# RMS norms of a two-layer hybrid encoder: inverse root by exponential and logarithm on ScalarE

**Profile.** One profiled execution on the slowest core, in us unless ns is written; L12 is line 12 of the kernel. 1 busy time (PEld: TensorE's weight loads), 2 busy tenths in 40 slices (PEclk: granted clock), 3 DMA queues, 4 the chain that ended last, 5 costly groups with the idle time before them and its releaser, 6 DMA issues.

```text
span 3117.3 us, 37173 instructions; the slowest of 8 cores (3095.5 to 3117.3 us)
## 1 busy us (share of the span) xinstructions
PE 2613.1 (84%) x12405; PEld 1192.5 (38%) x12405; DVE 1687.0 (54%) x2144; ACT 1179.5 (38%) x1634; POOL 236.6 (8%) x410
## 2 busy tenths in 40 slices
PE   4756758947999899988979779749999999999996
PEld 2422324523443343433434334414433444444443
DVE  4654625645577655556365646555577654244243
ACT  2232325524655523233322454516665323133121
POOL 1101100110000010000000000100000000000000
PEclk7988879968999999998999889869999999999997
DMA  6857577451322245353453764452231353334454
GB/s 205 261 174 207 174 157 153 117 128 47 69 42 60 62 72 143 62 110 59 97 124 66 194 142 110 123 127 33 60 72 33 86 116 83 63 66 81 95 104 112
DMA packets 174906, 334.43 MB, mean 107 GB/s; under 512 B 42680, under 2 KB 95744, under 8 KB 168576
## 3 DMA queue, kind: packets, MB, share of 16 engines
q0 software_dynamic: 62272, 175.93, 28.8%
q1 hardware_dynamic: 112448, 156.12, 17.2%
HBM read 373.56 MB, written 75.60 MB: 144 GB/s over the span
## 4 chain that ended last, share of the span: by engine, by line
PE 61%; DVE 13%; ACT 8%; DMA 7%; issue 6%; SPq 3%; POOLq 1%; DVEq 1%; ACTq 0%; POOL 0%
PE ps L791 14%; PE ps L805 11%; PE ps L662 10%; PE ps L668 5%; PE ps L495 4%; PE ps L680 4%; PE ps L724 2%; PE ps L587 2%; DVE arena L1181 2%; DMA yscr<-arena 1%; ACT arena L1027 1%; DVE arena L1193 1%; ACT arena L841 1%; DMA arena<-adaw 1%; DVE arena L1281 1%
## 5 line engine op out<-in xcount | busy, mean ns | idle before, releaser
L662 PE MATMUL ps<-arena 128*128 128x512 bf16 x2048 | 488.5, 381 | 19.2 <-ACT arena L991 19.2
L805 PE MATMUL ps<-arena 128*128 128x512 bf16 x2048 | 461.8, 385 | 42.0 <-DVE arena L1600 41.2
L791 PE MATMUL ps<-arena 128*128 128x512 bf16 x2048 | 447.4, 379 | 16.2 <-DVE arena L1586 16.2
L1125 ACT ACTIVATE arena<-ps 128x512 f32<-128x512 f32 x256 | 153.4, 600 | 449.8 <-PE ps L791 440.9
L1586 DVE SCALAR_TENSOR_TENSOR arena<-ps,arena 128x512 bf16<-128x512 f32 x256 | 176.9, 692 | 257.9 <-ACT arena L1125 257.5
L805 PEld LDWEIGHTS ps<-arena 128*128 128x128 bf16 x2048 | 199.5, 99 | 295.9 <-issue 68.9
L991 ACT ACTIVATE arena<-ps,arena 128x512 f32<-128x512 f32 x256 | 174.2, 689 | 357.5 <-PE ps L662 333.4
L662 PEld LDWEIGHTS ps<-arena 128*128 128x128 bf16 x2048 | 198.4, 98 | 269.7 <-issue 35.7
L791 PEld LDWEIGHTS ps<-arena 128*128 128x128 bf16 x2048 | 198.9, 97 | 260.1 <-issue 20.6
L668 PE MATMUL ps<-arena 128*128 128x512 bf16 x1024 | 264.1, 379 | 31.7 <-DVE arena L1431 28.4
L1431 DVE SCALAR_TENSOR_TENSOR arena<-arena,ps 128x512 f32<-128x512 f32 x192 | 131.5, 685 | 205.6 <-ACT arena L991 103.0
(11 more groups left out here) (214 smaller groups left out, 3303.7 us busy)
## 6 DMA issues: line engine op xcount, KB each, us to landing
arena<-adaw POOLq DMA_DIRECT2D x48, 1024.0 KB, 8.5
arena<-wff POOLq DMA_DIRECT2D x72, 512.0 KB, 6.2
arena<-wff POOLq DMA_DIRECT2D x32, 1024.0 KB, 9.7
xscr<-arena SPq DMA_DIRECT2D x16, 1024.0 KB, 18.9
arena<-angscr SPq DMA_DIRECT2D x128, 128.0 KB, 3.8
arena<-yscr SPq DMA_DIRECT2D x32, 512.0 KB, 5.9
arena<-wgate POOLq DMA_DIRECT2D x64, 256.0 KB, 3.9
arena<-xscr SPq DMA_DIRECT2D x32, 512.0 KB, 4.5
```

Source lines behind the costliest of these rows:

```text
L662: mm = pe.matmul(banks[4 + t % 2], lhsT=B.wgb[w % 3][:, kc, :], rhs=B.hT[:, kc, tt * 512:(tt + 1) * 512], start=kc == 0, stop=kc == 7)
L791: mm = pe.matmul(banks[2 + g % 3], lhsT=B.w1b[fi % 2][:, kc, fc % 4 * 128:(fc % 4 + 1) * 128], rhs=B.h2[:, kc, t2 * 512:(t2 + 1) * 512], s ...
L805: mm = pe.matmul(banks[5 + o % 2], lhsT=B.w2b[di % 3][:, fc, :], rhs=B.f1[:, fc, t2 * 512:(t2 + 1) * 512], start=fc == 0, stop=fc == 15)
L1125: act.activation(out=B.fsq[g % 2], in_=banks[2 + g % 3], func=AF.Square).then_inc(f_act.sem, f_act.mark(l, g))
```

**Old kernel.**

| what | value |
| --- | --- |
| timed runs (3) | 3131.16, 3306.99, 3410.72 us; median 3306.99 |
| the profiled execution's own time | 3118.9 us |
| its span, slowest core | 3117.3 us |
| spans of the eight cores | 3095.5 to 3117.3 us |
| mean granted TensorE clock of the cores | 0.921 to 0.927 of full |
| TensorE busy | 2613.1 us (84%) |
| VectorE busy | 1687.0 us (54%) |
| ScalarE busy | 1179.5 us (38%) |
| chain that ended last | PE 61%, DVE 13%, ACT 8%, DMA 7%, issue 6% |

**Computes.**

```python
D_MODEL, BATCH, SEQ, DEPTH, EPS = 1024, 8, 2048, 2, 1e-6

def rmsnorm(x, g):
    xf = x.astype(jnp.float32)
    r = lax.rsqrt(jnp.mean(xf * xf, axis=-1, keepdims=True) + EPS)
    return (xf * r).astype(x.dtype) * g

for l in range(DEPTH):
    mod = cond @ ada_w[l] + ada_b[l]
    sh1, sc1, g1, sh2, sc2, g2 = jnp.split(mod, 6, axis=-1)
    h = rmsnorm(x, norm1_g[l]) * (1.0 + sc1) + sh1
    z = h @ w_in[l]                      # projections of the four mixers
    ...                                  # pooling, SSM, RG-LRU, gMLP, gated merge
    x = x + g1 * (merged @ w_out[l])
    h2 = rmsnorm(x, norm2_g[l]) * (1.0 + sc2) + sh2
    f = jnp.square(jax.nn.relu(h2 @ w_ff1[l])) @ w_ff2[l]
    x = x + g2 * f
return rmsnorm(x, final_g)
```

**Change tried.** The root on ScalarE becomes a logarithm with the same scale and bias, and a second ScalarE instruction takes the exponential of minus half of it, in place, once the first has finished. The reciprocal on VectorE goes, and so does VectorE's wait for it; VectorE's first multiplication now waits for the exponential. In the final norms the step that held the reciprocal stays as a step with waits alone.

```diff
         def act_rms_rt(P, l, which, tt, R):
             ...
-            P.e.activation(out=R.rt, in_=banks[0], func=AF.Sqrt, bias=B.epsc[:, 0:1], scale=1.0 / D).then_inc(r_rt.sem, r_rt.mark(l, which, tt))
+            P.e.activation(out=R.rt, in_=banks[0], func=AF.Ln, bias=B.epsc[:, 0:1], scale=1.0 / D).then_inc(r_rt.sem, r_rt.mark(l, which, tt, "ln"))
+            P.wait_ge(r_rt, l, which, tt, "ln")
+            P.e.activation(out=R.rt, in_=R.rt, func=AF.Exp, scale=-0.5).then_inc(r_rt.sem, r_rt.mark(l, which, tt))
...
-                act.activation(out=B.ort, in_=banks[0], func=AF.Sqrt, bias=B.epsc[:, 0:1], scale=1.0 / D).then_inc(o_act.sem, o_act.mark("rt", n))
+                act.activation(out=B.ort, in_=banks[0], func=AF.Ln, bias=B.epsc[:, 0:1], scale=1.0 / D).then_inc(o_act.sem, o_act.mark("ln", n))
+                P.wait_ge(o_act, "ln", n)
+                act.activation(out=B.ort, in_=B.ort, func=AF.Exp, scale=-0.5).then_inc(o_act.sem, o_act.mark("rt", n))
...
         def dve_rms(P, l, which, tt, R):
-            dve_rms_rt(P, l, which, tt, R)
             dve_rms_x(P, l, which, tt, R, range(8))
-
-        def dve_rms_rt(P, l, which, tt, R):
-            P.wait_ge(r_rt, l, which, tt)
-            P.e.reciprocal(out=R.rt, in_=R.rt).then_inc(r_xn.sem, r_xn.mark(l, which, tt, "rt"))
-            P.wait_ge(r_xn, l, which, tt, "rt")
 
         def dve_rms_x(P, l, which, tt, R, cs):
             dve = P.e
             sl = slice(tt * 512, (tt + 1) * 512)
+            P.wait_ge(r_rt, l, which, tt)
...
-                if tt in (1, 2) and do == 4:
-                    dve_rms_rt(P, l, 1, tt - 1, B.f_rms)
                 if tt in (1, 2) and do > 4:
                     dve_rms_x(P, l, 1, tt - 1, B.f_rms, range((do - 5) * 3, min(8, (do - 4) * 3)))
...
         def dve_last(P, what, n, c):
             dve = P.e
-            if what == "recip":
+            if what == "first":
                 P.wait_ge(o_act, "rt", n)
-                dve.reciprocal(out=B.ort, in_=B.ort).then_inc(o_dve.sem, o_dve.mark("recip", n))
-                P.wait_ge(o_dve, "recip", n)
                 if n > 0:
                     P.wait_ge(o_pe, "tr", n * 4 - 1, 1)
```

More of the change, by code:

```diff
@@ L460, in last_at @@
                 return []
-            return [("sq", tt, n)] * (n < 4) + [("sum", tt, 0)] * (n == 6) + [("rt", tt, 0)] * (n == 7) + [("recip", tt, 0)] * (n == 8) + [("yn", tt, n - 9)] * (9 <= n < 17) + [("tr", tt * 4 + (n - 18) // 3, 0)] * (n >= 18 and n % 3 == 0 and n < 30) + [("ot", tt * 4 + (n - 19) // 3, 0)] * (n >= 19 and n % 3 == 1 and n < 31)
+            return [("sq", tt, n)] * (n < 4) + [("sum", tt, 0)] * (n == 6) + [("rt", tt, 0)] * (n == 7) + [("first", tt, 0)] * (n == 8) + [("yn", tt, n - 9)] * (9 <= n < 17) + [("tr", tt * 4 + (n - 18) // 3, 0)] * (n >= 18 and n % 3 == 0 and n < 30) + [("ot", tt * 4 + (n - 19) // 3, 0)] * (n >= 19 and n % 3 == 1 and n < 31)
         def fill_at(k):
@@ L1604, in dve_program @@
                         if l == DEPTH - 1 and o == 58:
-                            dve_last(P, "recip", 2, 0)
+                            dve_last(P, "first", 2, 0)
                         if l == DEPTH - 1 and 58 <= o < 60:
@@ L1612, in dve_program @@
                     join(P, "dve", ("mlp", l))
-            dve_last(P, "recip", 3, 0)
+            dve_last(P, "first", 3, 0)
             for c in range(8):
```

**After the run.** The edit saved 1.3% of the run time.

The changed kernel takes 3091 us where the kernel before takes 3130 to 3131 us. The ratio is 0.9872, with a 95% interval of 0.9848 to 0.9896: 1.28% faster, or 40 us. (Both kernels also had runs in a slower state of the chip, 3413.68 us the longest of the changed one; they are left out of the ratio.)

The account below looks back on a forecast made before the run. TensorE was taken to bound the kernel, but to stand still at norms behind the root and reciprocal chain. 14 exposed norms at 2.7 us gave 38 us, taken as 30; from 3131 and 3119 us, 3097 us was expected, range 3070 to 3125.

Parts of the forecast that it names:

- class, within 2%: Whole kernel: time within 2% of before, chance 0.92; faster by over 2% 0.06, slower by over 2% 0.02.
- The base: Times the forecast of 3097 us started from: lowest timed run of before, 3131 us, and the profiled 3119 us.
- The price of one exposed norm: Between root and first multiplication: 3.55 us less 0.85 us for exponential and hand-overs, so 2.7 us shorter per exposed norm.
- The count of 14 exposed norms: Three in layer 0's front, four in layer 1's, most at the MLP, the last final norm; 38 us in all.
- 8 us off: Cut from 38 to 30 us for layer 0 front's transfers, the output projection and matmuls VectorE already feeds in time.
- The rival with more table loads: At the norms: logarithm and exponential get different tables, up to 34 more loads, 44 us, ending near 3145 us; no separate chance.

**Why the prediction was right and where it was wrong.**

**Main cause.** The change made the kernel 1.28% faster (40 us of 3131) because a reciprocal of 3.35 us on VectorE, in the path between root and first multiplication, gave way to an exponential of 0.63 us on ScalarE. With the reciprocal put back in that place, beside the exponential, the kernel took about 3139 us, 1.0024 of the time before, so the whole gain was gone. With the same reciprocals put where VectorE waits for ScalarE anyway, the kernel kept 22 of the 40 us, with VectorE's work back at 1686 us.

**The time.** The prediction gave 3097 us with a range of 3070 to 3125 us; the changed kernel took 3091 us. The sum behind it was 30 us to gain, and 40 came. Its class, within 2%, was right. The base was loose: the prediction named 3131 us and the 3119 us of the profiled execution, and 3097 us lies 34 us under the one and 22 us under the other. Against 3307 us, which the table of before gives as the median of the first three runs, 3097 us would say 6%, which no row supports; the base to state was 3131 us alone.

**The price of one exposed norm** was said to be 2.7 us: 3.55 us between root and multiplication less 0.85 us for exponential and hand-overs. The changed kernel has 0.89 us there, so an exposed norm gained 2.66 us. This was right where ScalarE had nothing else behind the root: the last norm of layer 1's front went from 11.57 to 8.84 us, and the stage of the last final norm gained 2.4 us. A pair of norms in the output projection gained 4.9 of 5.3 us.

**The count of 14 exposed norms was the step that failed.** It took every reciprocal that the chain of waits passed through as one that would give all its time back: three in layer 0's front, four in layer 1's, six of the eight at the MLP (what is left of the 14) and one at the end. Where ScalarE's program has the next tile's square right behind the root (three norms in layer 1's front and one in each layer's second MLP pass), ScalarE did this square of 3.62 us beside the reciprocal of 3.37 us and had only 0.89 us to spare before the first shift. The exponential took 0.7 us of that, since it stands in front of the square. Without the reciprocal, VectorE filled its two temporary tiles and stood still for 2.71 us, until ScalarE came out of the square. So such a norm, from the start of the root or logarithm to its last shift, became shorter by 0.35 us at most, and the first of layer 1's front not at all (11.50 us before and after); this front with its four norms gained 3.9 us, not 10.8. With the square cut to an eighth in both kernels, the same change was worth 11.5 us in that front, and 63 us in the kernel.

**That the sum came out close was luck.** The 14 norms at 2.7 us each were 38 us, and the stages with norms gained 41.1 us. Layer 1's front gave 6.9 us less than its share. The last MLP pass, with the third of the final norms, was not in the count at all and gave 6.2 us. The eight norms at the MLP gave 18.0 us for 16.2, layer 0's front 10.6 us for 8.1. The prediction then took 8 us off for transfers in layer 0's front, the output projection and matmuls that are fed in time, and nothing of the kind was lost. In layer 0's front VectorE was behind: a root that was done at 347.1 us was taken up at 375.25 us, after steps of the state-space preparation. There the reciprocals were work and not latency, so the three that were late were worth 3.5 us each, and the squares, done long before, hid nothing. With the reciprocals kept but moved ahead of the wait this front stayed at 214.5 us, against 214.1 us before and 203.5 us after.

**TensorE's clock was not in the sum.** In the last MLP pass one reciprocal was on the chain, and the pass got 6.2 us shorter. TensorE had stood still there for 3.9 us, and its granted clock was then 0.61 and 0.54, near the lower of the two levels; 8 transposes and 16 matmuls took 1.94 and 5.08 us. With the shorter wait TensorE stood still for 0.2 us, the clock stayed at 1.00, and they took 1.06 and 3.45 us. That is 2.5 us of the 6.2. The Trainium skill, page "TensorE: Matmul & The Clock Gate", part 1, says that a monitor halves the clock of TensorE when the engine has had little to do; these rows agree. With the reciprocals kept but moved ahead of the wait, the wait and the slow matmuls were both gone (60.7 us for the pass); no run separates the clock from the wait before it.

**The rival with more table loads** (44 us, 3145 us in all) did not come about. The loads at the norms are six before and six after, 1283 ns each, and the exponential has none. The rows of before had shown it, in an exponential with a load and a logarithm behind it without one. The Trainium skill, page "ScalarE: Activation LUTs", section "Table sets: the hidden batching unit", says the same of ln and then exp: one table set has both, with one load. This trace agrees, in the order logarithm and then exponential too.

**What stays open.** The kernel with the moved reciprocals lost 18 us against the changed one, and its stages account for 14 of them, 11.0 in layer 0's front and 2.8 in the second MLP passes; the rest is within the intervals. The stretch before the first norm took 212.0 us in the profiled execution of the kernel before and 216.8 us in that of the changed one, but 219.8 us in the kernel before with the short square alone, which changes nothing there either: it differs by that much from one execution to the next.

**What to carry to other kernels.**

Before an instruction on the chain is priced at its full length, look at what the engine that has to take the next step does beside it, and at what the replacement adds to that engine. ScalarE had a square of 3.62 us beside the reciprocal of 3.37 us and 0.89 us to spare behind it; the exponential that replaced the reciprocal used 0.7 us of that, and 0 to 0.35 us came back of 2.7. Then ask of each place whether the instruction waits for its input (latency, which can also be cured by moving it) or its input waits for it (work in a queue, which only goes by removal): the start of the instruction against the end of its producer tells, 0.1 us in one front and 28 to 50 us in the other. Count what a wait does to TensorE's granted clock behind it. And state a time against one base, the one that the result will have.

**What the runs showed of the hardware.**

- The reciprocal of a 128x512 f32 tile takes 3.35 us on VectorE, the multiplication of two tiles of that size and a scalar per partition 0.75 us; the exponential of it takes 0.63 us on ScalarE and the logarithm 0.69 us, which here also reads PSUM and a bias of its own per partition. The exponential behind the logarithm had no table load in any of the 16 inner norms; a load takes 1.28 us.
- A wait behind an instruction costs TensorE more than its length when the granted clock falls after it: after 3.9 us of standing still, 5.08 us in place of 3.45 us for 16 matmuls of 128x512, begun in a window with a granted clock of 0.54.
